# Gated attention's output and gate kept with positions on partitions

**Trace summary.** The page is one execution under the profiler, slowest core; times in us unless marked ns, Lnnn a source line. Parts: engine busy times, 40 slices in busy tenths (PEclk is TensorE's granted clock), DMA queues, the critical chain, the costliest instruction groups (busy, mean ns, idle before and its releaser), DMA issues. The chain is left out here.

```text
span 2058.2 us, 29111 instructions
## 1 busy us (share of the span) xinstructions
PE 2042.5 (99%) x11424; PEld 1679.4 (82%) x11424; DVE 1424.0 (69%) x2131; ACT 976.8 (47%) x1323; POOL 223.6 (11%) x391
## 2 busy tenths in 40 slices
PE   9999999999999999999999999999999999999998
PEld 8778788778777878888888888888888888888887
DVE  6687668756866688766757776766656668766477
ACT  5454544455445447655546544545433334433333
POOL 3000000000000003245301121111100000000000
PEclk9999999999999999999999999999999999999999
DMA  6143252425142525367566787776977657756664
GB/s 188 53 122 116 70 167 60 134 62 170 57 123 62 175 68 168 126 227 217 190 225 209 251 315 265 271 279 236 339 245 267 194 193 230 241 195 194 193 219 162
DMA packets 244329, 374.36 MB, mean 182 GB/s; under 512 B 18032, under 2 KB 119504, under 8 KB 244192
## 3 DMA queue, kind: packets, MB, share of 16 engines
q1 hardware_dynamic: 213536, 275.82, 41.4%
q0 software_dynamic: 30656, 96.67, 13.9%
HBM read 272.81 MB, written 99.61 MB: 181 GB/s over the span
## 5 line engine op out<-in xcount | busy, mean ns | idle before, releaser
L1781 DVE TENSOR_TENSOR w_lo<-w_b,w_hi 128x1024 fp32r<-128x1024 f32 x142 | 173.6, 1224 | 154.3 <-ACT w_hi L1748 154.0
L1748 ACT ACTIVATE w_hi<-raw 128x1024 fp32r<-128x1024 f32 x142 | 150.1, 1059 | 232.3 <-PE main L71 98.3
L1781 DVE TENSOR_TENSOR w_lo<-raw,w_hi 128x1024 fp32r<-128x1024 f32 x142 | 173.7, 1224 | 111.4 <-ACT w_hi L1748 111.2
L1748 ACT ACTIVATE w_hi<-w_b 128x1024 fp32r<-128x1024 f32 x142 | 150.0, 1057 | 157.5 <-PE aux L71 79.7
L69 PE MATMUL main<-xT_lo,w_hi 128*128 128x512 f32 x512 | 210.4, 411 | 0.0
L71 PE MATMUL main<-xT_hi,w_hi 128*128 128x512 f32 x512 | 200.1, 391 | 0.0
L70 PE MATMUL main<-xT_hi,w_lo 128*128 128x512 f32 x512 | 199.7, 390 | 0.0
L1137 DVE TENSOR_TENSOR w_lo<-raw,w_hi 128x1024 fp32r<-128x1024 f32 x114 | 138.8, 1221 | 70.9 <-ACT w_hi L811 69.2
L69 PE MATMUL main<-x_lo,w_hi 128*128 128x512 f32 x448 | 174.3, 389 | 0.2 <-ACT z L2092 0.2
L69 PE MATMUL sc<-x_lo,w_hi 128*128 128x512 f32 x448 | 174.3, 389 | 0.2 <-ACT z L2092 0.2
L70 PE MATMUL sc<-x_hi,w_lo 128*128 128x512 f32 x448 | 174.3, 389 | 0.0
(11 more groups left out here) (306 smaller groups left out, 4499.4 us busy)
## 6 DMA issues: line engine op xcount, KB each, us to landing
raw<-in_w_in_dram SPq DMA_DIRECT2D x80, 512.0 KB, 3.9
h_dram<-z SPq DMA_DIRECT2D x64, 512.0 KB, 4.0
raw<-h_dram SPq DMA_DIRECT2D x112, 256.0 KB, 2.7
w_b<-h_dram SPq DMA_DIRECT2D x112, 256.0 KB, 2.8
h_dram<-h_s SPq DMA_DIRECT2D x48, 512.0 KB, 4.0
raw<-in_w_out_dram SPq DMA_DIRECT2D x32, 512.0 KB, 3.5
raw<-in_w_ff_dram SPq DMA_DIRECT2D x32, 512.0 KB, 6.2
w_b<-in_w_ff_dram SPq DMA_DIRECT2D x32, 512.0 KB, 6.2
```

Source lines behind the costliest of these rows:

```text
L1748: act.activation(hi, slot_tile(ff, m), ACT.Copy).then_inc(ff.hi_done, 1)
L1781: dve.tensor_tensor(lo, slot_tile(ff, m), hi.bitcast(F32), ALU.subtract).then_inc(ff.lo_done, 1)
```

**Starting point.**

| | before |
|---|---|
| time, median of three | 2060.44 us |
| profiled execution, its own time | 2059.97 us |
| its span | 2058.2 us |
| TensorE busy (PE) | 2042.5 us, 99% |
| VectorE busy (DVE) | 1424.0 us, 69% |
| ScalarE busy (ACT) | 976.8 us, 47% |
| granted TensorE clock | 0.999 |
| 40 to 760 us (mixer): PE idle of 720 us | 5.5 us |
| 344 to 368 us: DVE busy of 24 us | 21.2 us |
| start of one product to the next in a piece (128x512) | 0.23 us |
| one attention (359.85 to 361.20 us) and one score (354.59 to 355.62 us) on PE | 1.35 us, 1.03 us |
| one convolution half on DVE (324.04 to 326.92 us) | 2.9 us |
| one silu or low half on DVE, 128x512 | 0.68 us |

**Reference program.**

```python
def rms_norm(x, g):
    xf = x.astype(jnp.float32)
    y = xf * lax.rsqrt(jnp.mean(jnp.square(xf), axis=-1, keepdims=True) + RMS_EPS)
    return y * g.astype(jnp.float32)
...
    z = h @ w_in
    q, k, v, g, a_low, c_b, c_c, c_h, xq = jnp.split(z, offsets, axis=-1)
...
    o = gla_chunked(q, k, v, log_a)              # [B, S, 4 heads, 128]
    o = rms_norm(o, gla_norm_g).astype(h.dtype)
    y_gla = (o * jax.nn.silu(g.reshape(B, S, GLA_HEADS, GLA_DV))).reshape(B, S, GLA_WIDTH)
    y_conv = c_b * causal_short_conv(c_c * c_h, conv_w)
...
    return jnp.concatenate([y_gla, y_conv, y_xa], axis=-1) @ w_out
```

**Change tried.** The attention's two products swap their operands, so its output has positions on partitions. ScalarE copies it from the bank and sums its squares along the free axis, 128 elements at a time. The gate becomes a second row group of 16 pieces ahead of the three column tiles of the convolution; ScalarE copies its four banks out, and the sigmoids read the copies. VectorE multiplies output, inverse deviation and gate per chunk and head. TensorE then turns the rows back, four 128x128 transposes for each of four heads in the `aux` bank: the first pair's behind the second and third attention of the second pair, the second pair's behind the first and third piece of the next output product. The norm's weight is applied where ScalarE and VectorE read that bank for the high and low halves.

```diff
 OB_XA, OB_GLA, OB_USES = 0, 4, 12
-AUX_LOW, AUX_GATE, AUX_GLA, AUX_PAIR, AUX_USES = 0, 1, 3, 7, 17
-ACT_STEPS_FIRST, ACT_STEPS = 12, 24
+AUX_LOW, AUX_GATE, AUX_K, AUX_USES = 0, 1, (3, 8), 17
+AUX_STATE, AUX_Y = ((4, 5, 6, 7), (9, 10, 12, 14)), ((11, 13), (15, 16))
+FREE_K, FREE_STATE, FREE_Y, FREE_USES = (3, 8), ((4, 5, 6, 7), (9, 10, 11, 12)), ((11, 12), (13, 13)), 13
+ACT_STEPS_FIRST, ACT_STEPS = 15, 27
 DVE_STEPS_FIRST, DVE_STEPS = 96, 108
 K_ORDER = [3, 0, 2, 1]
...
-ROWS_USED_B = 34
+K_READY = [2, 4, 6, 8]
+ROWS_USED_B = 46
 X_BEFORE = (0, 6, 9, 13)
-Y_TILE = [6, 7, 4, 0, 1, 5, 2, 3]
+Y_TILE = [6, 7, 0, 1, 4, 5, 2, 3]
+Y_BEHIND = (0, 2)
 
 
...
-                aux_turn(t, AUX_GLA + AUX_PAIR * hp + 1 + c)
+                aux_turn(t, FREE_STATE[hp][c])
+                if hp == 1 and c >= 2:
+                    pe.wait_ge(y_ready, 8 * t + c + 1)
                 if hp == 0:
                     pe.wait_ge(main_free[c], turn(t, J_V) + 1)
                 for e in range(2):
                     vh = v_rows[:, c, DV * (2 * hp + e):DV * (2 * hp + e) + DV]
-                    pe.matmul(ob[:, DV * e:DV * e + CH], vh, probs[:, CH * e:CH * e + CH], start=True, stop=False)
-                    ins = pe.matmul(ob[:, DV * e:DV * e + CH], state[:, hp, e, :], q_dec[:, tok],
+                    pe.matmul(ob[:, DV * e:DV * e + DV], probs[:, CH * e:CH * e + CH], vh, start=True, stop=False)
+                    ins = pe.matmul(ob[:, DV * e:DV * e + DV], q_dec[:, tok], state[:, hp, e, :],
                                     start=False, stop=True)
...
-            def mean_square(t, hp, e):
-
-                aux_turn(t, AUX_GLA + AUX_PAIR * hp + 5 + e)
-                pe.wait_ge(sq_ready, 4 * t + 2 * hp + e + 1)
-                pe.matmul(aux[:, :], ones[:, :], rr[:, e, :], start=True, stop=True).then_inc(aux_done, 1)
+            def y_transposes(t, hp, e):
+
+                aux_turn(t, FREE_Y[hp][e])
+                if hp == 1 and e == 1:
+                    pe.wait_ge(y_ready, 8 * t + 7)
+                pe.wait_ge(yrow_ready, 8 * t + 4 * hp + 4)
+                for c in range(NCH):
+                    ins = pe.transpose(aux[:, P * c:P * c + P], o_rows[hp][:, c, DV * e:DV * e + DV], ident[:, :])
+                ins.then_inc(aux_done, 1)
...
                             x_transposes(X_BEFORE.index(piece))
                         output_piece(t, J_OUT_A, piece // 4, piece % 4)
+                        if piece in Y_BEHIND:
+                            y_transposes(t - 1, 1, Y_BEHIND.index(piece))
+                    pe.wait_ge(y_ready, 8 * t)
                 pe.wait_ge(sc_free[0], SC_USES * t + SC_FIRST + 4)
...
                     for i in range(done, done + n):
-                        column_quarter(t, J_B0 + i // 4, i % 4)
+                        if i < 16:
+                            row_piece(t, J_G, i // 4, i % 4, xT_hi, xT_lo, 2 * (i // 4))
+                        else:
+                            column_quarter(t, J_G + i // 4, i % 4)
                     done += n
...
-                quarters(1)
+                quarters(9)
                 for c in range(NCH):
                     score(t, 1, c)
                     if c == 0:
                         transpose_k(t, 1)
                     quarters(3)
                     attend(t, 1, c)
-                quarters(1)
-                mean_square(t, 1, 0)
-                quarters(1)
-                mean_square(t, 1, 1)
+                    if c in (1, 2):
+                        y_transposes(t, 0, c - 1)
+                quarters(2)
                 assert done == 32
...
+                if piece in Y_BEHIND:
+                    y_transposes(NBLK - 1, 1, Y_BEHIND.index(piece))
...
+                    act.activation(y_hi[:, Y_TILE[i], :], xy_raw[:, i, :], ACT.Copy).then_inc(yhi_ready, 1)
+                elif i in (4, 5):
+                    act.wait_ge(yraw_ready, 2 * t + i - 3)
+                    act.activation(y_hi[:, Y_TILE[i], :], y_raw[:, 0, :], ACT.Copy).then_inc(yhi_ready, 1)
...
+                    hp, head = (0, i - 2) if i < 4 else (1, i - 6)
+                    act.wait_ge(aux_done, AUX_USES * t + AUX_Y[hp][head] + 1)
+                    act.activation(y_hi[:, Y_TILE[i], :], aux[:, :], ACT.Copy, scale=rms_g[:, 0:1]
+                                   ).then_inc(yhi_ready, 1)
...
             def copy_o(t, hp, c):
                 act.wait_ge(ob_done, OB_USES * t + OB_GLA + 4 * hp + c + 1)
+                if hp == 1 and c == 0:
+                    act.wait_ge(y_ready, 8 * t + 2)
+                act.activation(o_rows[hp][:, c, :], ob[:, 0:2 * DV], ACT.Copy)
+                act.wait_ge(ob_free, OB_USES * t + OB_GLA + 4 * hp + c)
+                for e in range(2):
+                    at = 8 * hp + 2 * c + e
+                    ins = act.activation(squares[:, DV * e:DV * e + DV], ob[:, DV * e:DV * e + DV], ACT.Square,
+                                         accum_out=o_sums[:, at:at + 1])
+                ins.then_inc(ob_free, 1)
+
+            def inverse_rms(t, hp, c0, c1, steps):
+                act.wait_ge(ob_free, OB_USES * t + OB_GLA + 4 * hp + c1)
+                at = slice(8 * hp + 2 * c0, 8 * hp + 2 * c1)
+                steps.mark(act.activation(o_sums[:, at], o_sums[:, at], ACT.Ln, scale=1.0 / DV, bias=eps_rms[:, :]))
+                steps.settle()
+                act.activation(o_scale[:, at], o_sums[:, at], ACT.Exp, scale=-0.5).then_inc(rms_ready, 1)
+
+            def copy_gate(t, c):
+
                 if c == 0:
-                    act.wait_ge(yraw_ready, 6 * t + 3 * hp)
-                act.activation(oT[:, :, CH * c:CH * c + CH], ob[:, 0:2 * CH].rearrange("p (e n) -> p e n", e=2),
-                               ACT.Copy).then_inc(ob_free, 1)
-
-            def square(t, hp):
-                act.wait_ge(on_ready, 4 * t + 2 * hp)
-                act.wait_ge(ob_free, OB_USES * t + OB_GLA + 4 * hp + 4)
-                for e in range(2):
-                    act.activation(rr[:, e, :], oT[:, e, :], ACT.Square).then_inc(sq_ready, 1)
-
-            def inverse_rms(t, hp, e):
-                use = AUX_USES * t + AUX_GLA + AUX_PAIR * hp + 5 + e
-                act.wait_ge(aux_done, use + 1)
-                act.activation(rr[:, e, :], aux[:, :], ACT.Ln, scale=1.0 / DV, bias=eps_rms[:, :]).then_inc(aux_free, 1)
-                act.wait_ge(aux_free, use + 1)
-                act.activation(rr[:, e, :], rr[:, e, :], ACT.Exp, scale=-0.5).then_inc(rms_ready, 1)
-
-            def sigmoid(t, g, steps):
-
-                tile_done(t, GATE_TILE[g])
-                use = (1, 2, 4, 5)[g]
-                gate_in(t, use)
-                buf = gin[:, use % 2, :]
-                steps.mark(act.activation(buf, main[GATE_TILE[g] % 4][:, :], ACT.Exp, scale=-1.0))
+                    act.wait_ge(expo_ready, 4 * t + 1)
+                copy_tile(t, J_G + c, out_gate[c])
+
+            def sigmoid(t, c, steps):
+
+                buf = sig[:, c % 2, :]
+                act.wait_ge(main_free[c], turn(t, J_G) + 1)
+                if c >= 2:
+                    act.wait_ge(silu_ready, 4 * t + c - 1)
+                steps.mark(act.activation(buf, out_gate[c], ACT.Exp, scale=-1.0))
                 steps.settle()
                 steps.mark(act.activation(buf, buf, ACT.Ln, bias=ones[:, 0:1]))
                 steps.settle()
...
                 next_split(t, J_V + 3)
                 copy_o(t, 0, 0)
                 copy_o(t, 0, 1)
-                next_split(t, J_B0)
+                next_split(t, J_G)
                 copy_o(t, 0, 2)
-                sigmoid(t, 0, steps)
                 exponentials_q(t, 1)
                 copy_o(t, 0, 3)
-                square(t, 0)
+                inverse_rms(t, 0, 0, 4, steps)
+                copy_gate(t, 0)
                 exponentials_k(t, 1)
-                next_split(t, J_G0)
-                inverse_rms(t, 0, 0)
+                copy_gate(t, 1)
+                next_split(t, J_G + 1)
+                copy_gate(t, 2)
+                copy_gate(t, 3)
+                sigmoid(t, 0, steps)
                 sigmoid(t, 1, steps)
-                next_split(t, J_G1)
+                next_split(t, J_G + 2)
+                copy_k_dec(t, 1)
+                sigmoid(t, 2, steps)
+                sigmoid(t, 3, steps)
+                copy_o(t, 1, 0)
+                next_split(t, J_G + 3)
+                conv_c(t, 1)
+                copy_o(t, 1, 1)
+                inverse_rms(t, 1, 0, 2, steps)
                 y_part(t, 2)
-                inverse_rms(t, 0, 1)
+                next_split(t, J_B0)
+                copy_o(t, 1, 2)
+                y_part(t, 3)
+                y_part(t, 4)
                 next_split(t, J_C1)
-                copy_k_dec(t, 1)
-                y_part(t, 3)
-                conv_c(t, 1)
-                y_part(t, 4)
-                copy_o(t, 1, 0)
+                copy_o(t, 1, 3)
+                inverse_rms(t, 1, 2, 4, steps)
```

(204 more changed lines are left out.)

**Predicted.** The prediction took TensorE, busy 99% of the span, to bound the mixer. Added waits near 9 us a block, 36 us in four, less 9 us saved, gave 27 us slower: 2086 us, range 2068 to 2102.

**After the run.** The kernel now needs 1.5% more time.

The changed kernel takes 2091.99 us (median of four, 2087.81 to 2092.65) against 2060.43 us: the ratio is 1.0149 (95% interval 1.0131 to 1.0166), 31.6 us slower. The profiled execution took 2087.81 us.

The account below looks back on a forecast made before the run.

Parts of the forecast that it names:

- TensorE sets the end in the mixer: Mixer: TensorE is busy 99% of the span, so its time saved comes off the end and its added waits lengthen it.
- The saving: TensorE, four blocks: transposes replacing mean-square products save 7 us, and 1.9 us of waits go; together 9 us off.
- The added waits: TensorE standing for VectorE's order in each block: near 9 us a block, 36 us in four.
- The first transposes: Behind the second pair's second attention: VectorE needs 5 us, TensorE about 2 us, so TensorE stands about 3 us.
- The third attention behind convolution and mask: Convolution (2.9 us) and mask with low half (4.08 us) against 5.7 us of TensorE work: 1.4 us wait.
- The second transposes: A weight split and a state update stand ahead of them on VectorE: 0.7 us wait.
- The last transposes: They wait for a low half behind the last convolution and two splits: 2.4 us.
- The second pair's decays: Preparation starts after the first gate tile's copy instead of before: about 1.3 us, with the late first mask.
- The other side: VectorE 3 us further ahead, gated products 0.15 us: waits below 2 us a block, 2056 us; faster given 0.11.

Follow-up runs that it names:

- reordered kernel: Against the changed kernel: first pair's and last transposes later, convolution taps moved back, second pair's decay exponentials ahead of the first gate copy; 2065.91 us (ratio 1.0030).

**Why the prediction was right.**

**The main cause.** The change made the kernel slower because it gave VectorE's work deadlines that its fixed order can't meet, and TensorE, the engine that sets the end, stands for it. TensorE's idle time went from 15.7 to 45.7 us. A trace row shows it: the first transposes of each block stand 2.90 us for the state update that frees the bank. Reordering alone, with every operation of the change kept, took the time from 2091.99 to 2065.91 us.

**That TensorE sets the end in the mixer was the starting point.** It held: the waits came out in the time. One of its two supports was empty, though. The page before gives VectorE 0% of the chain that ended last, but that chain covered only the last 42% of the span, behind the mixer. What carries the step is TensorE's idle time there, 5.5 us of 720.

**The saving was forecast at 7 us of product time and 1.9 us of waits.** This held, with the first a little over-sized. Four transposes instead of a mean-square product over 512 columns, 16 times: in the reordered kernel, whose profiled execution stayed at the full clock, TensorE was busy 2036.4 us against 2042.5 before, 6.1 us less. The waits of the mean squares went. The Trainium skill, "TensorE: Matmul & The Clock Gate", Part 4, puts a 128x128 transpose at about 275 ns in one kernel's context; the trace agrees with 272 to 273 ns here for most. They overlap, so that four hold the next product up by only 0.44 us.

**The added waits were forecast at 9 us a block.** Measured are about 8.

- The first transposes: 3 us forecast, 2.90 measured in each block. The difference was right, its two sides were not: VectorE needed 4.5 us, not 5 (366.16 to 370.70 us), and TensorE 1.7, not 2 (366.16 to 367.86). That the two errors cancelled was luck.
- The third attention behind convolution and mask: 1.4 us forecast (the terms give 1.3), 1.29 and 1.24 measured in the first and last block. In the other two the lower clock had made TensorE late enough, and there was no wait.
- The second transposes: 0.7 forecast, 0.81 measured.
- The last transposes: 2.4 forecast, 1.75 in three blocks and 2.65 in the last.
- The second pair's decays, which are prepared later than before, and its first mask: 1.3 forecast together, 0.89 and 0.91 measured, 1.8 in all, so under-sized.

These sizes could be read ahead because VectorE took its work in the order of its program: the state update started at 370.00 us, although its input was there at 367.86, behind the gated products and the weight split that stand ahead of it. The Trainium skill, same page, "Architectural detail", says that ScalarE and VectorE are strict FIFO; the trace agrees.

**The granted clock was missing from the sum.** Net 27 us were forecast and 31.6 measured. In the profiled execution idle time added 30.0 us, the cheaper products took 6.1 off, and the lower clock put about 4.0 back (2040.4 busy less 2036.4), which makes its 27.9. So this execution came near the forecast with a term that the forecast did not have. The other three ran at a mean clock of 0.993 or 0.994 instead of 0.998 and took 4 to 5 us more. How their TensorE time was made up was not traced. An estimate comes from a kernel that differs only in the place of the last transposes: at a mean clock of 0.994 its TensorE was busy 2045.3 us, 8.9 above the 2036.4. Behind the 2.9 us wait the window of 368 to 376 us has a granted clock of 0.79, a mix of the levels 2.4 and 1.2 GHz. The Trainium skill, the same page, Part 1, says that the throttled state is the default and activity releases it; the rows agree, as the clock fell behind such waits and was full again in the windows after.

**Which wait matters is not where it is read.** The transposes' wait for the bank was the largest in the list (14.9 us), and the prediction's first term. Putting the transposes two pieces later removed it and gave nothing: 4.37 us appeared ahead of the third attention, near the 2.90 and 1.29 us that had stood there in two parts, and the kernel took 2095.23 us. The binding quantity is VectorE's 11.8 us between the second mask and the low half, against 7.0 us of TensorE work. Taking 2 us of convolution taps out of that stretch took 8.0 us of waits off in four blocks and 13.4 us of time; 5.0 us of it is TensorE's busy time, as less of it was at the lower clock.

**The other side** (VectorE far enough ahead, waits under 2 us a block, 2056 us) did not happen, but its mechanism is real. It needs a shorter queue: with the reordering, one weight split moved behind the low half, and the gated products cut to one column, the kernel took 2056.00 us, ratio 0.9978 (0.9969 to 0.9988). The waits of the change were then 5.8 us, under 2 us a block. This kernel leaves out the gate and the inverse deviation for the other 127 columns of each head, so it shows what the shorter queue is worth and is no finished kernel. How much of that a complete kernel could reach by order alone was not tried.

**What to carry to other kernels.**

Before work is moved from the busiest engine to one with 69% load, add up the other engine's in-order queue between two consecutive deadlines, not over the span. Here that was 11.8 us against 7.0, though VectorE's total had not grown. A consumer placed as soon as its input may be ready sets a deadline; where the busiest engine has independent pieces left, it can stand behind them. That alone brought time where no later deadline was missed: the last transposes' wait fell from 7.9 to 1.5 us. Where the next deadline hangs on the same queue, as at the third attention, only a shorter queue ahead of it did. A wait's size in the list is not its worth: undo it and see what appears behind it.

**What was not expected of the hardware.**

- A wait of TensorE can cost more than its length. In the changed kernel the clock fell behind the 2.90 us wait in the second and third block (0.79 in the window behind, each time) and stayed full behind the same wait in the first and last. With 4.3 to 4.4 us at the third attention it fell in all four blocks (0.67 to 0.71 in one window and 0.86 to 0.90 in the next), and all of TensorE's products took 2047.4 us instead of 2040.4.
- The length of the wait does not decide it alone. With the transposes later and the taps moved, the clock fell behind waits of 2.2 to 2.3 us in three of four blocks. In the reordered kernel the same attention waits as long, and the mean clock was 1.000. What makes the difference is not shown here. First the changed kernel's window with its first 2.90 us wait, then a row and the window behind it from each of the other two:

```profile
160.00:168.00 8.00, 5.10 (x84) 4.14 (x84) 7.67 (x20) 3.22 (x10) 0.00 (x0) 1.00 0.22 68
...
169.42 0.46 PE L585 MATMUL ob<-v_rows,xpT 128*128 128x128 f32 x2 [2.29 <-DVE y_lo L1264]
168.00:176.00 8.00, 6.58 (x84) 5.55 (x85) 6.35 (x19) 0.90 (x5) 0.00 (x0) 0.79 0.22 69
...
168.39 0.46 PE L585 MATMUL ob<-v_rows,xpT 128*128 128x128 f32 x2 [2.30 <-DVE y_lo L1264]
168.00:176.00 8.00, 7.29 (x94) 5.87 (x94) 6.71 (x20) 2.56 (x8) 0.00 (x0) 1.00 0.21 68
```

- One long wait was not shown to be dearer than two short ones of the same sum: idle time was 45.8 against 45.7 us, and the time 2095.23 against 2091.99 us, but the intervals of the two ratios overlap.
- Four gated products of 128 columns took 1.13 us, where one such operation over 512 columns (the normalisation of the kernel before) took 0.75: cut in four it costs about half as much again. Each gated product also does in one operation what two did before.
